# mLSTM gate preparation placed between the dense tiles of the second layer's in-projection, and states zeroed in the turning stage

## The diff under test

The gate preparation is no longer a phase of its own. The second layer's in-projection gets a function of its own that does the tail tile third, right after the first two tiles, and lets POOL's queue store it and read it back. The steps of the gate preparation are then spread over the later tiles: each step stands behind the weight cut (on DVE) or the eviction (on ACT) of a given tile, the transposes of TensorE stand ahead of tile 22 and its small matmuls between tiles 22 and 23. Between the tail and the loop the order of the tiles is 3, 2, 4, 5. The gates live in the scratch tile of the normalisation, the running sums are written over the softplus, and two more tiles share memory. The separate phases that zero the states (one in each layer) are gone: DVE zeroes at the start of the turning stage, while its loads run. The HT buffer is allocated behind the gate tiles.

```diff
-def zero_states_phase(nc, tiles):
-    with phase(nc, "zeroed") as s:
-        ...
-def turn_states_phase(nc, K, outs, ins):
+def turn_states_phase(nc, K, outs, ins, zeros=()):
...
                 def _(dve):
+                    for t in zeros:
+                        dve.memset(t, 0.0).then_inc(s["zeroed"], 1)
...
-def mlstm_prep_phase(nc, A, K, ztail, m_out):
+def odd_in_phase(nc, A, K, gain, shift, w, zc, ztail, m_out):
...
+        tmp = sbuf(ctx, nc, "norm_tmp", [P, 4, T])
+        zt = tmp[0:tail, 3]
+        g = tmp[0:8]
         bs = sbuf(ctx, nc, "b_sum", [8, 2, T])
+        wi, reset = g[:, 2:4], MN
...
                 @block.tensor
                 def _(pe):
+                    def tile(j, k):
+                        pe.wait_ge(low[k], j + 1)
+                        pe.wait_ge(z_ok[k], j)
+                        matmul_tile(pe, ps[:, k], (WU[:, k], WL[:, k]), X, KD).then_inc(mm_done[k], 1)
+                    def columns():
+                        pe.wait_ge(s["rows"], 1)
+                        for c in range(NCH):
+                            for n, src in enumerate((g[:, 0:2], wi, bs)):
+                                for d in range(2):
+                                    o = c * 48 + n * 16 + d * 8
+                                    mm = pe.transpose(pc[:, o:o + 8], src[:, d, c * P:c * P + P], K["ident"][0:8, 0:8])
+                        mm.then_inc(s["cols"], 1)
+                    def chunk_ends():
+                        ...
+                    for k, mm in first_tiles(pe, ps, (WU, WL), X, norm):
+                        mm.then_inc(mm_done[k], 1)
+                    pe.wait_ge(s["tail_lower"], 1)
+                    pe.wait_ge(z_ok[0], 1)
+                    matmul_tile(pe, ps[0:tail, 0], (WtU[:], WtL[:]), X, KD).then_inc(s["tail_mm"], 1)
+                    tile(1, 1)
+                    pe.wait_ge(s["tail_out"], 1)
+                    tile(1, 0)
+                    with pe.Fori(2, pairs - 1) as j:
+                        for k in range(2):
+                            tile(j, k)
+                    columns()
+                    tile(pairs - 1, 0)
+                    chunk_ends()
+                    tile(pairs - 1, 1)
...
                 def _(act):
+                    tile(0, 0)
+                    tile(0, 1)
+                    gates_tail()
+                    tile(1, 1)
+                    tile(1, 0)
+                    for t in range(4, ML_T):
+                        tile(t // 2, t % 2)
+                        if t == 4:
+                            capped()
+                        elif t == 7:
+                            softplus()
+                        elif t == 20:
+                            ends()
+                        elif t == 22:
+                            columns()
+                    chunk_ends()
...
                 def _(dve):
+                    def cut(j, k):
+                        dve.wait_ge(w_in[k], j * 16 + 16)
+                        if j:
+                            dve.wait_ge(mm_done[k], j)
+                        upper(dve, WU[:, k], W[:, k]).then_inc(up[k], 1)
...
+                    cut(1, 1)
+                    cut(1, 0)
+                    bias()
+                    for t in range(4, ML_T):
+                        cut(t // 2, t % 2)
+                        if t == 8:
+                            capped()
+                        elif t == 9:
+                            log_sigmoid()
+                        elif t == 10:
+                            sums()
+                        elif 11 <= t < 11 + NCH:
+                            maxima(t - 11)
+                        elif t == 11 + NCH:
+                            rows()
+
+                @block.gpsimd
+                def _(pool):
+                    def rest(j, k):
+                        pool.wait_ge(up[k], j + 1)
+                        pool.wait_ge(mm_done[k], j)
+                        lower(pool, WL[:, k], W[:, k], WU[:, k]).then_inc(low[k], 1)
+
+                    def store(j, k):
+                        pool.wait_ge(z_ok[k], j + 1)
+                        pool.dma_start(zc[2 * j + k], z[:, k, :]).then_inc(stored[k], 16)
+                    pool.wait_ge(s["tail_upper"], 1)
+                    lower(pool, WtL[:], Wt[:], WtU[:]).then_inc(s["tail_lower"], 1)
+                    store(0, 0)
+                    store(0, 1)
+                    rest(1, 1)
+                    rest(1, 0)
+                    pool.wait_ge(s["tail_out"], 1)
+                    pool.dma_start(ztail, zt).then_inc(s["tail_st"], 16)
+                    store(1, 1)
+                    pool.wait_ge(s["tail_st"], 16)
+                    pool.dma_start(g, ztail.rearrange("(g h) t -> h g t", g=4)).then_inc(s["gates_in"], 16)
+                    rest(2, 0)
+                    store(1, 0)
+                    rest(2, 1)
+                    with pool.Fori(3, pairs) as j:
+                        for k in range(2):
+                            rest(j, k)
+                            store(j - 1, k)
+                    store(pairs - 1, 0)
+                    store(pairs - 1, 1)
...
-                zero_states_phase(nc, [rk_ctx[:], gd_ctx[:]])
                 with ExitStack() as t:
-                    turn_states_phase(nc, K, [], even_states(nc, t, A["state_rwkv"], A["state_gdn"], rk_lat, gd_lat))
+                    turn_states_phase(nc, K, [], even_states(nc, t, A["state_rwkv"], A["state_gdn"], rk_lat, gd_lat),
+                                      [rk_ctx[:], gd_ctx[:]])
...
-                    mixer_in_phase(nc, K, K["gain"][:, 1, 0], shift(1, 0), A["ml_w_in"][0], ML_T, 32, zc2, ztail2, None, ML_O)
...
+                        odd_in_phase(nc, A, K, K["gain"][:, 1, 0], shift(1, 0), A["ml_w_in"][0], zc2, ztail2, mm_out)
...
-                            mlstm_prep_phase(nc, A, K, ztail2, mm_out)
-                            zero_states_phase(nc, [ml_ctx[:]])
...
+                                    turn_states_phase(nc, K, [], odd_states(nc, t, A["state_mlstm_c"], A["state_mlstm_n"], ml_lat),
+                                                      [ml_ctx[:]])
```

More of the change, by code:

```diff
@@ L2624, in turn_states_phase @@
         ps = psum(ctx, nc, "state_ps", [P, 8, 512])
-        with phase(nc, "loaded", "out_t", "out_c", "in_t", "in_c", "stored") as s:
+        with phase(nc, "loaded", "out_t", "out_c", "in_t", "in_c", "stored", "zeroed") as s:
             jobs_out = [j for x in outs for j in x[2]]
@@ L2869, in _ @@
                             outputs(i - 1)
-def mlstm_prep_phase(nc, A, K, ztail, m_out):
+def odd_in_phase(nc, A, K, gain, shift, w, zc, ztail, m_out):
+    X = (K["HU"], K["HL"])
     MN, MC, WE = K["MN"], K["MC"], K["WE"]
+    tail = 4 * H_C
     with ExitStack() as ctx:
-        g = sbuf(ctx, nc, "gates", [8, 4, T])
-        t0 = sbuf(ctx, nc, "softplus", [8, 2, T])
+        W = sbuf(ctx, nc, "in_w", [P, 2, KD, P])
+        WU, WL = [sbuf(ctx, nc, n, [P, 2, KD, P]) for n in ("in_w_upper", "in_w_lower")]
+        Wt, WtU, WtL = [sbuf(ctx, nc, n, [P, KD, tail]) for n in ("tail_w", "tail_w_upper", "tail_w_lower")]
+        z = sbuf(ctx, nc, "z_tile", [P, 2, T])
+        tmp = sbuf(ctx, nc, "norm_tmp", [P, 4, T])
+        zt = tmp[0:tail, 3]
+        g = tmp[0:8]
         bs = sbuf(ctx, nc, "b_sum", [8, 2, T])
-        en = sbuf(ctx, nc, "minus_m", [8, 2, T])
-        wi = sbuf(ctx, nc, "m_minus_M", [8, 2, T])
-        reset = K["H"][0:8].rearrange("p c d -> p (c d)")[:, 0:2 * T].rearrange("p (d t) -> p d t", d=2)
+        wi, reset = g[:, 2:4], MN
         gb = sbuf(ctx, nc, "gate_bias", [8, 4])
@@ L2888, in mlstm_prep_phase @@
         we = sbuf(ctx, nc, "w_end", [8, 2, NCH])
+        ps = psum(ctx, nc, "in_ps", [P, 2, 3, 512])
         pc = psum(ctx, nc, "ml_cols", [P, 512])
         pw = psum(ctx, nc, "ml_we", [P, 512])
-        with phase(nc, "in", "bias_in", "bias_ok", "tanh", "abs_ready", "sp", "rows", "we_ok", "cols", "we_ps", "link_d",
-                   "link_a", "m_stored", "ctx_m") as s:
+        w_src = w[:, 0:ML_T * P].rearrange("(k p) (m c) -> m p k c", p=P, c=P)
+        with phase(nc, "w_in0", "w_in1", "upper0", "upper1", "lower0", "lower1", "tail_in", "tail_upper", "tail_lower", "tail_mm",
+                   "tail_out", "tail_st", "mm0", "mm1", "z0", "z1", "stored0", "stored1",
+                   "gates_in", "bias_in", "bias_ok", "tanh", "abs_ready", "sp", "rows", "we_ok", "cols", "we_ps", "link_d",
+                   "link_a", "m_stored", "ctx_m", *NORM_SEMS) as s:
+            norm = Norm(K, s, X, gain, shift, [tmp[:, i] for i in range(4)])
+            w_in, up, low, mm_done, z_ok, stored = [
+                [s[n + "0"], s[n + "1"]] for n in ("w_in", "upper", "lower", "mm", "z", "stored")]
+            pairs = ML_T // 2
             with nc.Block() as block:
@@ L2895, in _, with load @@
                 def _(sp):
-                    sp.dma_start(g[:], ztail.rearrange("(g h) t -> h g t", g=4)).then_inc(s["in"], 16)
```

(148 more changed lines are left out.)

## The program it belongs to

```python
SIZES_C = (D_CQK, D_CQK, D_CV, D_CV, 4 * H_C)     # 512, 512, 1024, 1024, 32: 24 tiles of 128 columns and a tail of 32

def mlstm_mixer(zc, gate_b, norm_g, c0, n0, m0):
    q, k, v, o, gates = split_cols(zc, SIZES_C)
    gates = soft_cap(gates.astype(F32) + gate_b).reshape(b, n, 4, H_C)     # 15 * tanh(t / 15)
    for d in range(2):
        seq = (q, k, v, gates[:, :, d], jax.nn.log_sigmoid(gates[:, :, 2 + d]))
        ...
        h_d, c_d, n_d, m_d = mlstm_chunked(*seq, c0[:, d], n0[:, d], m0[:, d])
        ...

def mlstm_chunked(q, k, v, i_pre, log_f, c0, n0, m0):
    ...
        bcum = jnp.cumsum(fc, axis=-1)
        log_intra = jnp.where(incl, bcum[..., :, None] - bcum[..., None, :] + ic[..., None, :], -jnp.inf)
        log_inter = bcum + m[..., None]
        m_t = jnp.maximum(log_inter, jnp.max(log_intra, axis=-1))
        ...


```

## The kernel as it stood

| | before |
|---|---|
| time, median of three runs | 4551.94 us (4547.86 to 4554.14) |
| profiled execution: own time | 4556.42 us |
| profiled execution: span | 4554.5 us |
| granted TensorE clock, mean of the span | 0.902 |
| TensorE busy | 3880.1 us (85%) |
| DVE busy | 2176.3 us (48%) |
| ACT busy | 1020.8 us (22%) |
| POOL busy | 882.4 us (19%) |

### Profiler output for the unedited kernel

The page is one execution under the profiler, slowest core; times in us unless marked ns, Lnnn a source line. Parts: engine busy times, 40 slices in busy tenths (PEclk is TensorE's granted clock), DMA queues, the critical chain, the costliest instruction groups (busy, mean ns, idle before and its releaser), DMA issues. The chain is left out here.

```text
span 4554.5 us, 85783 instructions
## 1 busy us (share of the span) xinstructions
PE 3880.1 (85%) x34537; PEld 3567.5 (78%) x34537; DVE 2176.3 (48%) x3749; ACT 1020.8 (22%) x1709; POOL 882.4 (19%) x712
## 2 busy tenths in 40 slices
PE   5999786577776887689999999899397789999998
PEld 4999533366665776489999998899275789999998
DVE  3333454433333554647465556400366566546555
ACT  3100244322222343422010001201154032001001
POOL 2222000000001431102222222122023212222221
PEclk7999755788898898899999999999598899999999
DMA  3222587211111222301111111222133111111111
GB/s 138 88 89 87 179 284 253 102 50 53 49 44 56 82 76 69 133 28 43 45 36 45 44 42 30 62 92 80 31 95 94 44 33 39 49 42 35 46 44 65
DMA packets 418842, 341.24 MB, mean 75 GB/s; under 512 B 62340, under 2 KB 398397, under 8 KB 416029
## 3 DMA queue, kind: packets, MB, share of 16 engines
q1 hardware_dynamic: 407137, 268.20, 19.5%
q0 software_dynamic: 10304, 60.98, 3.3%
q10 hardware_dynamic: 1152, 8.39, 0.5%
HBM read 261.01 MB, written 76.48 MB: 74 GB/s over the span
## 5 line engine op out<-in xcount | busy, mean ns | idle before, releaser
L91 POOL TENSOR_TENSOR ffn_w_lower<-ffn_w,ffn_w_upper 128x1024 fp32r<-128x1024 f32 x164 | 393.3, 2398 | 1358.4 <-DVE ffn_w_upper L86 1358.4
L938 DVE SCALAR_TENSOR_TENSOR rstd<-u_tile,ffn_taps,rstd 128x945 f32<-128x945 f32 (+3 forms) x440 | 489.8, 1113 | 86.0 <-ACT rstd L885 72.0
L99 PE MATMUL ffn_ps<-HU,ffn_w_upper 128*128 128x384 f32 x2112 | 481.4, 335 | 28.7 <-DVE ffn_w_lower L91 25.7
L99 PE MATMUL ffn_ps<-HL,ffn_w_upper 128*128 128x384 f32 x2112 | 480.7, 335 | 0.0
L99 PE MATMUL ffn_ps<-HU,ffn_w_lower 128*128 128x384 f32 x2112 | 480.3, 335 | 0.0
L99 PEld LDWEIGHTS ffn_ps<-HU,ffn_w_upper 128*128 128x128 f32 x2112 | 376.8, 188 | 31.5 <-issue 28.8
L99 PEld LDWEIGHTS ffn_ps<-HL,ffn_w_upper 128*128 128x128 f32 x2112 | 377.5, 188 | 0.0
L99 PEld LDWEIGHTS ffn_ps<-HU,ffn_w_lower 128*128 128x128 f32 x2112 | 377.3, 188 | 0.0
L99 PE MATMUL ffn_out_ps<-g_upper,ffn_w_upper 128*128 128x384 f32 x1056 | 355.4, 337 | 22.9 <-DVE g_lower L91 14.4
L99 PE MATMUL ffn_out_ps<-g_lower,ffn_w_upper 128*128 128x384 f32 x1056 | 354.2, 335 | 0.0
L99 PE MATMUL ffn_out_ps<-g_upper,ffn_w_lower 128*128 128x384 f32 x1056 | 354.1, 335 | 0.0
(11 more groups left out here) (461 smaller groups left out, 6313.6 us busy)
## 6 DMA issues: line engine op xcount, KB each, us to landing
ffn_w<-in_ffn_w_in_dram SPq DMA_DIRECT2D x88, 512.0 KB
ada_w<-in_ada_w_dram SPq DMA_DIRECT2D x40, 1024.0 KB, 5.4
rwkv_units<-unit_rows POOLq DMA_DIRECT2D x8, 2304.0 KB, 8.6
un<-rwkv_units SPq DMA_DIRECT2D x36, 512.0 KB, 3.7
z_even<-z_tile POOLq DMA_DIRECT2D x31, 576.0 KB, 3.1
in_w<-in_ab_w_in_dram SPq DMA_DIRECT2D x31, 512.0 KB
gun<-gdn_units SPq DMA_DIRECT2D x72, 192.0 KB, 3.7
z_odd<-z_tile POOLq DMA_DIRECT2D x24, 576.0 KB, 4.9
```

Source lines behind the costliest of these rows:

```text
L91: return eng.tensor_tensor(out.bitcast(F32R), x, up, ALU.subtract)
L99: mm = pe.matmul(o, w(a).bitcast(F32R), r.bitcast(F32R), start=(first and n == 0), stop=(last and n == 2))
L938: dve.scalar_tensor_tensor(out=o, in0=i, scalar=tp[:, t:t + 1], in1=o, op0=ALU.mult, op1=ALU.add).then_inc(s["conv"] if n < NCONV else s[" ...
```

## Timing with the edit

Faster: a run takes 1.1% less time than it did.

| | before | after |
|---|---|---|
| time, median (range) | 4549.9 us (4537.28 to 4554.14, four runs) | 4498.89 us (4492.11 to 4501.48, four runs) |
| ratio of after to before | | 0.9888, interval 0.9872 to 0.9903 |
| profiled execution: own time / span | 4556.42 / 4554.5 us | 4492.11 / 4489.9 us |
| first dense matmul of the second layer's in-projection to first load of its turning stage | 386.14 us | 335.95 us |

A forecast was written before the change was run, and what follows sets the result against it. TensorE was taken to bound the second layer's in-projection, with the gate chain exposed behind it. A gain of 67.5 us less 9.5 given back leaves 58 us, predicting 4495 us (4484 to 4508), faster at 0.95.

The forecast's parts named there:

- the 65.0 us: Gate phase's first load to turning stage's first load, second layer: taken off the path, mLSTM state zeroing included; 65.0 us gained.
- fit beside the cuts: Second layer's dense tiles: DVE's and ACT's gate work, in pieces, fits beside cuts with some 9 us slack per tile.
- The feared way to slower: Twenty tiles from tile 4 wait 3.1 us (62 us), clock 0.50 for three tiles (37 us); about 4591 us; slower 0.02.
- wait about 3.5 us: Tile 4, straight after tile 2 in the same buffer, waits for its weights: 0.69 plus 2.39 us and signals, about 3.5 us.
- What is given back: Second layer's in-projection: costs set against the 67.5 us gain, 9.5 us for gate matmuls, tile 4's wait and last store.
- TensorE's gate matmuls: Gate transposes and small matmuls between dense tiles: 7.3 us at clock 0.50, estimated 4 to 5 us at full clock.
- the longer last store: End of the second layer's in-projection: the last store is now a full tile, allowed 1 us.
- The zeroing in the first layer: First layer's turning stage: zeroing of the states hides under that stage's loads, 2.5 us gained.

## Review

### Why the prediction was right, and which of its terms were too small

**The outcome and its main cause.** The forecast was 4495 us, faster by 57 us; 4498.89 us was measured, 51.0 us faster, with 44 to 58 us by the interval of the ratio (0.9872 to 0.9903). The main cause is overlap. The gate chain had stood bare between the dense in-projection and the turning stage, for most of the 65.0 us from its first load to that of the turning stage, while TensorE had nothing else to do; it now runs on DVE and ACT beside dense tiles that TensorE bounds. The measure is the stretch from the first dense matmul of the second layer's in-projection to the first load of the turning stage. With the merged phase kept but all gate steps put behind the last dense tile it took 380.3 us, against 335.95 us with the steps between the tiles and 386.1 us before. So 44.4 of the 50.2 us gained in the stretch are overlap: 51.1 us from the steps of DVE and ACT, less 6.75 us that TensorE's own gate work costs between the tiles (with that work moved behind the last tile, and the rest left between the tiles, the stretch took 329.20 us). The phase, the barrier and the reload that were saved are the smaller part: some 13 us, less 7 us that the early tail costs in the dense tiles, 5.8 us net.

**DVE's and ACT's gate work was expected to fit beside the cuts.** That held, and two runs show it. With only TensorE's transposes and small matmuls moved behind the last tile the stretch took 329.20 us; with no gate step at all it took 329.16 us. The two differ by 0.04 us, one execution each, so the gate work of DVE and ACT costs nothing that shows. On DVE it is some 54 us by the rows, of which some 21 are waiting for POOL (the last section): with all steps last and POOL idle they took 32.7 us. TensorE was busy for all 221 us in which most of it ran, at clock 1.00.

**The feared way to slower was that the gate work holds up the weight cuts of twenty tiles.** It did not happen, although the gate work did slow POOL twice: its remainder took 4.62 and 4.55 us instead of 2.39. POOL had waited about 9.6 us for the cut before each of these, and so had the time to spare.

**One tile was expected to wait about 3.5 us, because the turned order puts two tiles of one buffer behind each other.** It waited 3.68 us. With the turned order kept through all later pairs the wait was gone, and the stretch took 331.79 us, 4.2 us less.

**What is given back was put too small.** It was put at 9.5 us (4 to 5 for TensorE's gate matmuls, taken at 5, about 3.5 for the wait, 1 for the longer last store) and came to 14.8 us: the stretch lost 50.2 us instead of 65.0. The foreseen terms were right, 9.3 us in all: 3.5 us of transposes, 1.1 of small matmuls, 3.7 of wait, and 1.0 for the store, which was issued 6.4 us before the next stage's load where it had been 5.4. Two terms had no place in the sum; the falling clock stood only in the way to slower:

- the clock behind TensorE's wait and behind its narrow work. Behind the wait of 3.7 us and behind the 3.5 us of narrow transposes it fell to 0.50, the 1.2 GHz level, and dense matmuls then took 1.6 us longer in each case; where the wait was taken away, or the transposes put behind the last tile, that fall was gone;
- a table load of ACT, 1.28 us. The Exp on the transposed columns sits between the last two evictions, which need Sigmoid, so the table for the last eviction is loaded when TensorE has finished.

These are 4.5 us. With the foreseen terms they make 13.8 us, and 1.0 us stays unexplained; the clock at the first dense matmuls rose 2.8 us later in the trace of after, which by the starts of their rows cost 1.2 us, but no run separates it. So the forecast held by the right mechanism, with 5.3 us given back that it had not counted, and its range was wide enough for them. With the transposes and small matmuls moved behind the last tile, 6.75 us came back: work that was 4.6 us long, and the table load and the clock that came with it, now beside a store that has to be waited for anyway.

The Trainium skill, "TensorE: Matmul & The Clock Gate", Part 1, says that the lower clock is the default state and that activity lifts it. The traces agree: the clock fell from 1.00 behind a wait of 3.68 us, and did not where the wait was taken away. The fall behind the transposes is told by the rows alone: the profile shows TensorE busy for all 7.00 us from 3173.00 to 3180.00 us, and the clock falls within them.

The Trainium skill, "ScalarE: Activation LUTs", section "What ACT_TABLE_LOAD costs", gives 1.283 us for the load and some 1.38 us more for a drain, 2.66 us for a switch. Here the load took 1.28 us and the eviction started 1.30 us after the load did (3205.05 to 3206.35 us), so the drain is not seen and the measured 1.3 us stands.

**The zeroing in the first layer was put at 2.5 us.** From the last store issue of the phase before it to the first load of the turning stage 11.4 us passed before (837.35 to 848.78 us) and 8.8 us after (830.57 to 839.34 us): 2.7 us. It was not run by itself, so that the gain is the zeroing's is argued from these rows and not shown by a run. The second layer's zeroing is part of the 65.0 us: the turning stage's load came 3.3 us behind the last gate copy before (3273.67 to 3276.99 us), and 1.1 us behind it (3252.92 to 3254.00 us) with the gate steps last and no zeroing phase, so about 2.2 us.

### What to carry to other kernels

A serial chain of small operations between two dense phases can be laid beside dense tiles at no cost that shows, as here, where each piece was shorter than the slack of the engine's own work in a tile; read that slack from the wait before the weight cut and the remainder (here 11.8 us on DVE, 9.6 on POOL). The longest piece took DVE 9.7 us, waiting for POOL included; no run tried a longer one. Work on the engine that bounds the stretch is another matter: price it with its own time, and the clock that falls behind it, and put it where that engine waits anyway, such as beside a last store. Look for an order of two buffers that turns once in the middle, and for a change of ACT's table ahead of the last eviction.

### What the runs showed of the hardware that was not expected

POOL's subtraction and some DVE operations did not run beside each other. In the trace of after (DVE and POOL rows of the timeline):

```profile
2987.14 2.54 DVE L3053 TENSOR_SCALAR norm_tmp<-norm_tmp 8x4608 f32<-8x4608 f32 x1
2987.31 4.62 POOL L91 TENSOR_TENSOR in_w_lower<-in_w,in_w_upper 128x1024 fp32r<-128x1024 f32 x1 [9.57 <-DVE in_w_upper L86]
...
3012.13 7.14 DVE L3064 TENSOR_TENSOR_SCAN b_sum<-MN,norm_tmp 8x1152 f32<-8x1152 f32 x2
3012.30 4.55 POOL L91 TENSOR_TENSOR in_w_lower<-in_w,in_w_upper 128x1024 fp32r<-128x1024 f32 x1 [9.59 <-DVE in_w_upper L86]
```

The subtraction that starts 0.17 us behind a DVE operation of 2.54 us ends 2.25 us after that operation does, which is about its usual 2.39 us. The two scans took 5.1 us before and 7.1 us here, where the second has the subtraction beside it. So one waits for the other to end, though the DVE operation covers 8 partitions of 128. DVE loses more by it than POOL, some 21 us against 5: in each of the nine tiles of the running maxima an operation of 0.27 us took 2.24 or 2.25 us beside the subtraction (as at 3124.94 us), and the subtraction 2.49 instead of 2.39.

The Trainium skill, "SBUF — State Buffer", section "SBUF: two separate sides", calls the port pair that DVE and GpSimd share an exclusive lock that whoever starts first holds for the whole instruction. It says so of DVE operations in a two-port mode, or with two inputs in SBUF while the GpSimd operation reads SBUF. The scan has two such inputs and agrees with it; the operation of 2.54 us has one, and its wait agrees if it ran in such a mode, which no row shows.
